# A hybrid decoder block: attention by token rows, and a turn moved in the DeltaNet stage

## The chip, the cores and the metric

The kernel runs on the 8 cores of one Trainium2 chip. Each core computes one of the 8 batch rows (4096 tokens of 1024 features) with the full weights, and no core talks to another. The metric is the device time of the slowest core in microseconds. TensorE is called PE, VectorE DVE, ScalarE ACT, GpSimd POOL, and SyncE, which here only issues transfers, SP.

## The reference

One layer, float32 in and out, for x of 4096 x 1024 a core:

```python
h = rms_norm(x, norm1_w)
proj = h @ w_in            # q,k,v,z of mixer A (8 heads x 128), beta, decay,
                           # q,k,v of mixer B (3 groups x 4 heads x 128), gates A and B
# mixer A: causal conv of width 4 + SiLU on q,k,v; q,k l2-normalised; gated delta rule:
#   S_t = a_t (I - b_t k_t k_t^T) S_{t-1} + b_t k_t v_t^T ;  o_t = S_t^T q_t
o_a = rms_norm(o, dn_norm_w) * silu(z);   y_a = o_a @ w_proj_a
# mixer B: rotary on the first 32 of 128 head dims of q and k
for gi, (window, dil) in enumerate(((128, 1), (512, 4), (2048, 16))):
    # query t attends t - j*dil, j = 0..128
    s = q k^T * 128**-0.5;  m = max(s);  p = exp(s - m);  den = sum(p)
    out[gi], lse[gi] = (p / den) @ v, m + log(den)
alpha = softmax(stack(lse), axis=groups)
y_b = sum(alpha * out, groups) @ w_proj_b
x = x + (sigmoid(ga) * y_a + sigmoid(gb) * y_b) @ w_out
x = x + (silu(g) * u) @ w_down  where g, u = split(rms_norm(x, norm2_w) @ w_gate_up)
return rms_norm(x, final_norm_w)
```

## The kernel before

The program has six stages with a barrier between them (`phase_end`): norm, decay, delta (mixer A), attention (mixer B), merge, feed-forward. Every engine has its own function for each stage, with an order of instructions that is fixed in the code; semaphores join them. The normed and transposed activations hT (bf16) stay in SBUF until the feed-forward. The helper `Q.wait_ge` puts a wait in front of the next instruction of its engine; since an engine works in order, whatever stands behind a waiting instruction waits too.

**Delta.** 32 units (4 head pairs x 8 blocks of 512 tokens) pass through a pipeline of periods p with 20 slots each. In period p PE does the projections, convolutions and gates of unit p (`pe_delta_dense`, a list `FILLS` of 15 fills over two PSUM banks), the matrix inversion steps of units p-1 and p-2 (`pe_delta_chunk`), and the recurrence of unit p-3 (`pe_delta_rec`). At the end of the recurrence, in slot 16 to 18, DVE and POOL norm and gate the output (`on`), and in slot 19 PE transposes it (semaphore onT); DVE scales it into `ob` in slot 0 of the next period, and SP stores it to oaT_d.

**Attention.** 12 heads in turn (`HEADS`), feature-major. While PE does the 32 query blocks of head i, it also projects q, k and v of head i+1 (`pe_attn_dense`, 24 fills of 512 columns over two banks). The rotary part is a 32x32 matmul, two DVE products on 32 partitions, one of which reads the projection bank, and a POOL sum. Scores are keys x queries (128x256, one matmul), ACT takes the exponential without a maximum, DVE multiplies with a 0/1 mask, PE multiplies with v and with ones for the denominators. Numerators and denominators of the three groups of a head slot are added in SBUF (`num`, `den`, 4096 wide); after the third group DVE takes the reciprocal of `den` in one instruction (`rcp` in `dve_attn`) and stores the normed rows transposed to obT_d through two buffers `obs`. SP only stores these blocks.

**Merge.** For each of 8 blocks of 512 tokens and 8 column blocks: 28 matmuls of 512 columns (gates A and B, projections A and B), sigmoids on ACT, two products on DVE, a sum on POOL (`mg`). Then the output projection of the block's four token tiles, 64 matmuls, and the residual. SP loads x and oaT, obT and stores x1 through two buffers `x3`. POOL first issues 33 weight loads (`pool_merge`) and then works off its sums.

The lines on which the prediction's steps touch the old order:

```python
    elif g == 19:                                    # pe_delta_rec
        q.wait_ge(S["on"], u + 1)
        ...
    rcp(q, k.den, k.den).then_inc(S["rden"], 1)      # dve_attn, after a third group
```

Of the kernel before, what the change touches and what calls it, by code (L numbers as in the profile page):

```python
# [166 lines left out]
def build_program():  # L167
# [23 lines left out]
    k.c_cos = din("c_cos", [32, T])  # L191
    k.c_sin = din("c_sin", [32, T])
    k.c_pm = din("c_pm", [32, 32])
# [3 lines left out]
    k.obT_d = nc.dram_tensor("obT_d", [4, 128, T], BF16, kind="Internal").ap()  # L197
# [327 lines left out]
def dve_decay(k, q):  # L525
# [26 lines left out]
FILLS = (("p", 1, 0), ("p", 1, 1), ("c", 1, 0), ("p", 0, 0), ("c", 1, 1), ("p", 0, 1), ("c", 0, 0), ("p", 2, 0),  # L552
         ("c", 0, 1), ("p", 2, 1), ("st", 0, 0), ("c", 2, 0), ("z", 0, 0), ("c", 2, 1), ("z", 1, 0))
FUNITS = {"p": 8, "c": 4, "st": 1, "z": 8}
NF = len(FILLS)
TOTAL = sum(FUNITS[f[0]] for f in FILLS)

# [14 lines left out]
IDX = {f: i for i, f in enumerate(FILLS)}  # L572

# [9 lines left out]
def fill_free(k, f):  # L583

    u, i = divmod(f, NF)
    kind = FILLS[i][0]
    if kind == "p":
        return k.S["raw"], raw_count(u, i)
    if kind == "st":
        return k.S["st"], u + 1  # L590
    return k.S["silu"], silu_count(u, i)
# [16 lines left out]
LAST = NU + 3  # L608
# [50 lines left out]
def pe_delta_dense(k, q):  # L659

    S = k.S
    for u in range(NU):
        hp, b, h0, t0 = unit(u)
        for i, (kind, ti, hh) in enumerate(FILLS):
            f = u * NF + i
# [14 lines left out]
            elif kind == "c":  # L680
# [9 lines left out]
                ins.then_inc(S["fill"], 1)  # L690
                yield
# [23 lines left out]
def pe_delta_chunk(k, q, u, g):  # L715
# [19 lines left out]
    if g == 0:  # L735
# [5 lines left out]
        ins.then_inc(S["kT"], 1)  # L741
    elif g == 1:
# [3 lines left out]
        ins.then_inc(S["kk"], 1)  # L746
    elif g == 2:
# [4 lines left out]
        ins.then_inc(S["vT"], 1)  # L752
    elif g == 3:
# [4 lines left out]
        ins.then_inc(S["qk"], 1)  # L758
    elif g == 4:
# [4 lines left out]
        ins.then_inc(S["ipT"], 1)  # L764
    elif g < 17:
        lv, half = divmod(g - 5, 2)
        za = Z[lv % 2]
        if half == 0:
# [7 lines left out]
            ins.then_inc(S["nr%d" % z], 1)  # L776
        else:
# [3 lines left out]
            ins.then_inc(S["nz%d" % z], 1)  # L781
    elif g == 17:
# [3 lines left out]
        ins.then_inc(S["wTm"], 1)  # L786
    elif g == 18:
# [3 lines left out]
        ins.then_inc(S["um"], 1)  # L791


def pe_delta_rec(k, q, u, g):
# [14 lines left out]
    elif g < 16 and g % 4 == 2:  # L809
# [5 lines left out]
        if c == 0:  # L815
            q.wait_ge(S["ob"], u)
# [8 lines left out]
    elif g == 19:  # L825
        q.wait_ge(S["on"], u + 1)
        q.wait_ge(S["os"], 2 * u + 2)
        for j in range(8):
            o = (j % 2) * 512 + (j // 2) * 128
            ins = tr(q, O.bitcast(BF16)[:, o:o + 128], k.on[:, j, :], k.ident_b[:])  # L830
        ins.then_inc(S["onT"], 1)


def pe_delta(k, q):
    dense = pe_delta_dense(k, q)
    for p in range(LAST):
        for g in range(SLOTS):
            n = (g + 1) * TOTAL // SLOTS - g * TOTAL // SLOTS if p < NU else 0
            u, step = chunk_step(p, g)
# [12 lines left out]
def act_delta(k, q):  # L852
    S = k.S
    for p in range(LAST):
        for g in range(SLOTS):
            u, step = chunk_step(p, g)
            if u is not None:
                pz = u % 2
                z, v6 = u % 2, 6 * (u // 2)
                Y = ybank(k, u)  # L860
                Y3 = Y.rearrange("p (a b) -> p a b", a=8)
                if step == 4:
                    q.wait_ge(S["ipT"], u + 1)
# [328 lines left out]
def afill_slot(i):  # L1192

    for j in range(32):
        if (j + 1) * AUNITS // 32 >= (i + 1) * 8:
            return j
# [717 lines left out]
```

## Time and profile before

| | us |
|---|---|
| median of 2 runs (4274.99 and 4321.75) | 4298.37 |
| the profiled execution, its own time | 4272.9 |
| span of the page's core | 4268.8 |
| span of the core whose trace is read below | 4270.4 |
| spans of all 8 cores | 4242.6 to 4270.4 |
| mean granted TensorE clock of the cores | 0.926 to 0.931 |

Over the page's span PE is busy 80%, DVE 44%, ACT 33%, POOL 25%. The chain of work that ended last is 56% PE, 20% DVE, 8% ACT, 6% DMA. The profile lists durations per instruction and, for an engine's idle time, what ended it; shares over the whole span mix stages with different limits, so the stages are read one by one. The clock is given as a share of 2.4 GHz; its two levels are 2.4 and 1.2 GHz.

### The profile page before, as it was taken

To read this page: it belongs to the slowest core of one execution; us is meant where nothing else is said; L and a number is where in the kernel's file an instruction comes from. 1 tells how busy PE (TensorE), PEld (TensorE's weight loads), DVE (VectorE), ACT (ScalarE), POOL (GpSimd) and SP (SyncE) were. 2 spreads that over 40 slices of the span, in tenths; PEclk is the share of its full clock that TensorE was granted. 3 is DMA by queue.
4 is the path that set the end of the run, shared out by engine and by line. 5 is a ranking of instruction groups with operands and counts; after the bars stand their busy time and mean duration, and the time that the engine had idled before them with its cause. 6 is when DMAs were issued, how large, how long until landed. Compare 5 with 4: busy or idle time off the path is not lost.

```text
span 4268.8 us, 58019 instructions; the slowest of 8 cores (4242.6 to 4270.4 us)
## 1 busy us (share of the span) xinstructions
PE 3408.5 (80%) x23838; PEld 1864.8 (44%) x23838; DVE 1878.3 (44%) x2804; ACT 1401.2 (33%) x2269; POOL 1054.2 (25%) x946
## 2 busy tenths in 40 slices
PE   3888888888885778586785854788795999999999
PEld 3555555555553344253443432333342444444444
DVE  5466666666665354646455561222122222222212
ACT  5555555565553232232321321111111112111111
POOL 1445446445442322222221203111110000000000
PEclk9999999999997999898997967899997999999999
DMA  6212112012110101010101009221318543535341
GB/s 181 45 24 43 36 31 45 27 31 46 31 23 18 21 8 16 12 14 8 18 8 18 8 1 137 94 69 60 104 40 181 104 105 82 106 89 93 104 69 69
DMA packets 211575, 237.03 MB, mean 56 GB/s; under 512 B 75312, under 2 KB 174256, under 8 KB 211248
## 3 DMA queue, kind: packets, MB, share of 16 engines
q0 software_dynamic: 138432, 79.31, 14.4%
q1 hardware_dynamic: 72880, 154.02, 12.0%
q8 instruction: 188, 3.08, 0.3%
q14 instruction: 75, 0.61, 0.1%
HBM read 266.27 MB, written 46.33 MB: 73 GB/s over the span
## 4 chain that ended last, share of the span: by engine, by line
PE 56%; DVE 20%; ACT 8%; DMA 6%; issue 6%; POOL 4%; SPq 0%; DVEq 0%; POOLq 0%; ACTq 0%
PE ps L53 54%; DVE arena L73 13%; ACT arena L61 4%; DVE arena L83 3%; POOL arena L73 3%; DVE arena L87 2%; ACT arena L65 2%; PE ps L57 2%; DMA x_d<-arena 2%; ACT L61 2%; DMA arena<-x 1%; DMA arena<-w_out 1%; DMA arena<-x_d 1%; DVE arena L1015 1%; POOL arena L101 1%
## 5 line engine op out<-in xcount | busy, mean ns | idle before, releaser
L53 PE MATMUL ps<-arena 128*128 128x512 bf16 (+4 forms) x21102 | 3280.5, 312 | 619.0 <-DVE arena L73 404.0
L53 PEld LDWEIGHTS ps<-arena 128*128 128x128 bf16 (+1 forms) x21102 | 1705.3, 104 | 2106.4 <-DVE arena L73 422.4
L73 DVE TENSOR_TENSOR arena<-ps,arena 32x512 f32<-32x512 f32 (+4 forms) x976 | 741.8, 771 | 1434.2 <-PE ps L53 1179.6
L73 POOL TENSOR_TENSOR arena<-arena 128x1024 f32<-128x1024 f32 (+3 forms) x544 | 760.5, 1404 | 1714.1 <-DVE arena L73 1306.0
L61 ACT ACTIVATE arena<-ps 128x512 f32<-128x512 f32 (+4 forms) x947 | 470.0, 502 | 1629.1 <-PE ps L53 1628.7
L65 ACT CAST arena<-ps 128x512 bf16<-128x512 f32 (+1 forms) x736 | 531.6, 735 | 541.8 <-PE ps L53 540.4
L73 DVE TENSOR_TENSOR arena<-arena,ps 128x1024 bf16<-128x1024 bf16 (+2 forms) x448 | 413.5, 942 | 185.5 <-PE ps L53 185.0
L73 DVE TENSOR_TENSOR arena<-arena 128x256 bf16<-128x256 bf16 (+6 forms) x579 | 262.9, 462 | 495.7 <-ACT arena L61 427.6
L57 PE MATMUL ps<-ident_b,arena 128*128 128x128 bf16 x1536 | 155.6, 262 | 218.9 <-DVE arena L83 113.2
L61 ACT ACTIVATE arena<-arena 128x1024 bf16<-128x1024 f32 (+2 forms) x167 | 171.7, 1029 | 467.8 <-DVE arena L73 452.1
L101 POOL DMA_DIRECT2D arena<-w_gate_up x48 | 42.0, 882 | 898.0 <-PE ps L53 874.6
L57 PEld LDWEIGHTS ps<-ident_b,arena 128*128 128x128 bf16 x1536 | 126.2, 119 | 266.0 <-issue 171.8
L65 ACT COPY arena<-ps 128x512 f32<-128x512 f32 (+2 forms) x180 | 139.3, 774 | 172.2 <-PE ps L57 148.7
L95 POOL TENSOR_SCALAR_AFFINE_SELECT arena<-arena 128x1024 f32<-128x1024 f32 x64 | 80.4, 1256 | 247.7 <-DVE arena L73 245.4
L83 DVE SCALAR_TENSOR_TENSOR arena<-arena,stat 128x1024 bf16<-128x1024 f32 (+1 forms) x96 | 123.1, 1283 | 33.1 <-DMA arena<-x_d 30.8
L101 POOL DMA_DIRECT2D arena<-w_in x69 | 63.0, 926 | 221.7 <-SPq L259 124.9
L61 ACT ACT_TABLE_LOAD x78 | 100.1, 1283 | 48.2 <-SPq L259 43.7
L87 DVE RECIPROCAL arena<-arena 128x8 f32<-128x8 f32 (+1 forms) x36 | 109.5, 3042 | 0.4
L53 PE MATMUL ps<-arena,ones_b 128*128 128x128 bf16 x684 | 108.1, 232 | 0.0
L83 DVE SCALAR_TENSOR_TENSOR arena<-arena,ps 128x128 f32<-128x128 f32 x256 | 76.5, 340 | 5.5 <-PE ps L53 5.5
L1015 DVE TENSOR_REDUCE arena<-arena 128x8 f32<-128x1024 f32 x32 | 39.0, 1220 | 68.7 <-ACT arena L61 68.7
L69 DVE CAST arena<-arena 128x256 bf16<-128x256 f32 x128 | 57.1, 446 | 12.9
(34 smaller groups left out, 359.7 us busy)
## 6 DMA issues: line engine op xcount, KB each, us to landing
arena<-w_gate_up POOLq DMA_DIRECT2D x40, 1024.0 KB, 13.9
arena<-x SPq DMA_DIRECT2D x64, 512.0 KB, 5.7
arena<-x_d SPq DMA_DIRECT2D x64, 512.0 KB, 3.6
arena<-gcT_d SPq DMA_DIRECT2D x32, 512.0 KB, 5.3
x_d<-arena SPq DMA_DIRECT2D x32, 512.0 KB, 4.9
out<-arena SPq DMA_DIRECT2D x32, 512.0 KB, 2.6
arena<-w_in POOLq DMA_DIRECT2D x52, 256.0 KB, 8.0
arena<-w_in POOLq DMA_DIRECT2D x16, 512.0 KB, 6.5
```

What stands on the lines that cost most here:

```text
L53: return q.on(q.e.matmul(out, lhsT=lhsT, rhs=rhs, start=start, stop=stop))
L57: return q.on(q.e.transpose(out=out, in_=in_, identity=ident))
L61: return q.on(q.e.activation(out=out, in_=in_, func=func, **kw))
L65: return q.on(q.e.copy(out=out, in_=in_))
L69: return q.on(q.e.tensor_copy(out=out, in_=in_))
L73: return q.on(q.e.tensor_tensor(out=out, in0=in0, in1=in1, op=op))
L83: return q.on(q.e.scalar_tensor_tensor(out=out, in0=in0, scalar=scalar, in1=in1, op0=op0, op1=op1))
L87: return q.on(q.e.reciprocal(out=out, in_=in_))
L95: return q.on(q.e.affine_select(out=out, in_=in_, pattern=[[0, nb], [1, w]], compare_op=op, fill=fill, base=0, channel_multiplier=-1))
L101: return q.e.dma_start(out=out, in_=in_)
L1015: q.on(q.e.tensor_reduce(out=sm[:, 8, :], in_=k.osq, axis=mybir.AxisListType.X, op=ALU.add)).then_inc(S["ss"], 1)
```

## The change

**Delta.** The eight transposes of `on` become a fill `ot` of the dense list, one period later (`BACK` = 4), in a projection bank; PE's slot 19 is empty. DVE's `ob` moves from slot 0 to the fill's slot, behind that slot's step work. PE's 19 step semaphores become one for each of the two step banks (`ystep`).

**Attention.** Rewritten by token rows: queries on the partitions, two heads at once, 6 head pairs and groups (`ASTEPS`) x 32 query blocks = 192 steps w. q, k and v of a pair are projected in 48 blocks F of 512 tokens into a ring of 12 (six fills each, `PACE` spreads them over the steps). The 32 rotary rows of a block are gathered by SBUF copies into 128 partitions, rotated by POOL and copied back. Each step has scores, mask add, row maximum, exponential with the maximum as bias, four transposes, and the product with v and a column of ones. The rows of output (bf16), maximum and denominator go to a DRAM tensor o_d through three tiles `ot`.

**Merge.** PE joins the three groups: for each token tile DVE and ACT compute the weights from maxima and denominators, POOL builds scaled identities, PE multiplies the rows with them, which also turns them, and ACT copies the result to `obt`. Sigmoid becomes (1 + tanh(x/2))/2. In the feed-forward only semaphore names change.

```diff
-FILLS = (("p", 1, 0), ("p", 1, 1), ("c", 1, 0), ("p", 0, 0), ("c", 1, 1), ("p", 0, 1), ...
+FILLS = (("p", 1, 0), ("p", 1, 1), ("c", 1, 0), ("p", 0, 0), ("ot", 0, 0), ("c", 1, 1), ("p", 0, 1), ...
...
+            elif kind == "ot":                                   # pe_delta_dense
+                q.wait_ge(S["on"], u - BACK + 1)
+                for j in range(8):
+                    o = (j % 2) * 512 + (j // 2) * 128
+                    ins = tr(q, D_.bitcast(BF16)[:, o:o + 128], k.on[:, j, :], k.ident_b[:])
+                ins.then_inc(S["fill"], 1)
...
+            if 0 <= u < NU and g == FSLOT[OT]:                   # dve_delta, behind the slot's step
+                q.wait_ge(S["fill"], f + 1)
+                ts(q, f2(k.ob), bank(k, f % 2).bitcast(BF16), k.dnwh[:, 0:1], None, ALU.mult)...
...
+PACE = ((4, 0), (20, 56), (28, 96), (44, 152), (48, 170))
...
+    for w in range(-2, NW):                                      # pe_attn
+        n = units_by(w) - units_by(w - 1) ...
+        if w + 2 < NW:
+            scores(w + 2)
+        for _ in range(n // 3):
+            next(dense)
+        if 0 <= w + 1 < NW:
+            turn(w + 1)
+        for _ in range(n // 3):
+            next(dense)
+        if w >= 0:
+            values(w)
+        for _ in range(n - 2 * (n // 3)):
+            next(dense)
...
+    for w in range(-10, NW):                                     # act_attn
+        if 0 <= w + 2 < NW:
+            expo(w + 2)                                          # two ACTIVATE Exp 128x256
+        if w >= 0:
+            q.wait_ge(S["pv"], w + 1)
+            acopy(q, k.ot[w % 3]..., bank(k, 6 + w % 2)...).then_inc(S["ocn"], 1)
+        for f in range(48 * NF6):                                # then the fills of this step
+            if EVAC[f] != w:
+                continue
...
+    for w in range(-2, NW):                                      # dve_attn
+        u = w + 2
+        if u < NW:
+            q.wait_ge(S["s"], u + 1)
+            q.wait_ge(S["ex"], u - 1)
+            if u >= 3:
+                q.wait_ge(S["od%d" % (u % 3)], 16 * (u // 3))
+            tt(q, k.Sm[u % 2]..., bank(k, 2 + u % 2)..., bc_mid(k.amask[:, lo:256], 2), ALU.add)...
+            q.on(q.e.tensor_reduce(out=otf(k, u)[:, 0:2], in_=k.Sm[u % 2][:, :, lo:256], ..., op=ALU.max))...
+            ts(q, k.nb[:, u % 2, :], otf(k, u)[:, 0:2], -ASCALE, None, ALU.mult).then_inc(S["nb"], 1)
+        u = w + 1                                                # copy of the turned weights, waits pT
...
+        u = w
+        if u >= 0:
+            q.wait_ge(S["pv"], u + 1)
+            q.wait_ge(S["ocn"], u + 1)
+            cpy(q, otf(k, u)[:, 2:4], ov[:, :, 128]).then_inc(S["oc"], 1)
...
+    def rope(F):                                                 # pool_attn
+        q.wait_ge(S["rg%d" % r], 224 * (F // 2 + 1))
+        tt(q, k.rt1, k.R[r], k.cs[r][:, 0, :], ALU.mult)
+        tt(q, k.rt2, k.Rs[r], k.cs[r][:, 1, :], ALU.mult).then_inc(S["rt"], 1)
+        tt(q, k.Ro[r], k.rt1, k.rt2, ALU.add).then_inc(S["rop"], 1)
...
+    def gather(F):                                               # sp_attn
+        q.wait_ge(S["qkc"], 4 * F + 4)
+        for n in range(4):
+            dma(q, k.R[r][32 * n:32 * n + 32, :], k.aqk[0:32, n, sl])...
+            dma(q, k.Rs[r][32 * n:32 * n + 16, :], k.aqk[16:32, n, sl])...
+            dma(q, k.Rs[r][32 * n + 16:32 * n + 32, :], k.aqk[0:16, n, sl])...
...
+    for w in range(-10, NW + 1):                                 # sp_attn; tables: two loads of 256 KB
+        if w >= 1:
+            u = w - 1
+            q.wait_ge(S["oc"], u + 1)
+            dma(q, bass.AP(k.o_d.tensor, ...), k.ot[u % 3]).then_inc(S["od%d" % (u % 3)], 16)
+        for F in range(48):
+            if GSLOT[F] + 2 == w:
+                scatter(F)                                       # four copies, waits rop
+        for F in range(48):
+            if GSLOT[F] == w:
+                gather(F)
+                if F + 1 < 48:
+                    tables(F + 1)
...
+    for t in range(4):                                           # pool_merge, behind 33 weight loads
+        join(t)                                                  # two tt of 768 elements each
...
+    for t in range(4):                                           # pe_merge, ahead of the first columns
+        join(t)                                                  # 12 matmuls, waits jd and oj
...
+            if b < 7:                                            # pe_merge, output projection of a tile
+                join(4 * b + 4 + tt_)
...
-            act(q, k.sga[n % 2], bank(k, o_), AF.Sigmoid).then_inc(S["sg"], 1)
+            act(q, k.sga[n % 2], bank(k, o_), AF.Tanh, scale=0.5).then_inc(S["sg"], 1)
...
+    def jload(t):                                                # sp_merge, rows of one tile, 405 KB
+        q.wait_ge(S["jm"], 2 * (t - 2))
+        dma(q, k.oj[t % 3], k.o_d[:, t * 128:(t + 1) * 128, :].rearrange("g p c -> p g c"))...
```

GSLOT[F] is the step in which ACT evacuates the fourth fill of block F.

## Rows read from the trace of the kernel before

**Rows 1.** Windows: length, busy us (instructions) of PE, PEld, DVE, ACT, POOL, PE clock, DMA, GB/s

```profile
92.00:1385.40 1293.40, 1073.19 (x9984) 703.57 (x9984) 816.88 (x1224) 712.51 (x929) 624.83 (x560) 0.93 0.19 34
1385.40:2575.70 1190.30, 823.46 (x6552) 464.39 (x6552) 621.38 (x964) 320.34 (x705) 274.89 (x230) 0.89 0.11 13
2575.70:3228.20 652.50, 519.17 (x2304) 228.37 (x2304) 131.13 (x192) 114.68 (x193) 109.06 (x97) 0.91 0.37 86
...
1300.00:1385.00 85.00, 40.21 (x380) 30.98 (x378) 49.81 (x81) 24.43 (x29) 16.17 (x10) 0.67 0.04 13
```

**Rows 2.** Waits of the attention stage: who waited for whom, total us, times, longest

```profile
PE ps L53 <- DVE arena L73: 313.2, 264, 37.8
...
DVE arena L73 <- DMA obT_d<-arena: 18.2, 14, 1.9
...
PE ps L53 <- DMA arena<-w_in: 17.1, 1, 17.1
```

**Rows 3.** Groups of the attention stage by form: count, busy us, mean ns, idle before

```profile
L65 ACT CAST arena<-ps 128x512 bf16<-128x512 f32 x288 | 169.1, 587 | 215.7 <-PE ps L53 215.1
...
L61 ACT ACTIVATE arena<-ps 128x256 bf16<-128x256 f32 x300 | 115.1, 387 | 518.7 <-PE ps L53 518.7
...
L87 DVE RECIPROCAL arena<-arena 128x4096 f32<-128x4096 f32 x4 | 103.0, 25754 | 0.4
```

**Rows 4.** Timeline behind the first reciprocal: start, us, engine, line

```profile
1743.28 1.29 DVE L73 TENSOR_TENSOR arena<-arena 128x512 bf16<-128x512 f32 x2
1744.05 3.00 SPq L101 DMA_DIRECT2D obT_d<-arena  x3
1745.96 0.69 DVE L73 TENSOR_TENSOR arena<-arena 128x512 bf16<-128x512 f32 x1 [1.38 <-DMA obT_d<-arena]
```

**Rows 5.** Group of the merge stage by form, the columns of rows 3

```profile
L73 DVE TENSOR_TENSOR arena<-ps,arena 128x512 f32<-128x512 f32 x192 | 131.1, 691 | 520.8 <-PE ps L53 398.1 <-DMA arena<-x 101.7 <-POOL arena L73 14.9
```

**Rows 6.** Groups of the delta stage by form, the columns of rows 3

```profile
L73 POOL TENSOR_TENSOR arena<-arena 128x1024 f32<-128x1024 f32 x96 | 188.1, 1970 | 53.4 <-ACT arena L61 53.3
...
L73 POOL TENSOR_TENSOR arena<-arena 128x512 bf16<-128x512 bf16 x128 | 146.5, 1145 | 313.0 <-ACT arena L61 312.9
...
L1015 DVE TENSOR_REDUCE arena<-arena 128x8 f32<-128x1024 f32 x32 | 39.0, 1220 | 69.3 <-ACT arena L61 69.3
...
L78 DVE TENSOR_SCALAR arena<-ps,arena 128x1024 bf16<-128x1024 bf16 x32 | 23.8, 743 | 3.8 <-PE ps L57 3.8
...
L79 DVE TENSOR_SCALAR arena<-ps 128x8 f32<-128x8 f32 x64 | 7.5, 159 | 46.2 <-PE ps L53 46.1
```

**Rows 7.** Timeline of SP's queue, decay stage: first and last of four pitches

```profile
69.60 0.42 SPq L101 DMA_DIRECT2D arena<-c_tri  x1
...
71.50 0.42 SPq L101 DMA_DIRECT2D arena<-dt_bias  x1
```

**Rows 8.** Timeline of one delta period, PE and DVE

```profile
615.81 1.01 PE L57 MATMUL ps<-ident_b,arena 128*128 128x128 bf16 x8 [2.05 <-DVE arena L73]
...
629.51 2.29 DVE L73 TENSOR_TENSOR arena<-arena 128x1024 bf16<-128x1024 bf16 x2
...
632.90 0.93 PE L53 MATMUL ps<-arena 128*128 128x128 bf16 x5 [0.97 <-DVE arena L69]
```

**Rows 9.** Timeline of the merge stage: its start and first output projection

```profile
2605.43 7.97 PE L53 MATMUL ps<-arena 128*128 128x512 bf16 x28 [69.30 <-DMA arena<-w_proj_b]
...
2614.85 6.22 PE L53 MATMUL ps<-arena 128*128 128x512 bf16 x28 [1.45 <-DMA arena<-w_proj_b]
...
2634.55 0.92 POOL L101 DMA_DIRECT2D arena<-w_out  x1
...
2671.75 13.97 PE L53 MATMUL ps<-arena 128*128 128x512 bf16 x64 [3.05 <-DMA arena<-w_out]
...
2698.18 2.31 PE L53 MATMUL ps<-arena 128*128 128x512 bf16 x5 [12.46 <-DVE arena L73]
```

**Rows 10.** Timeline of 27 small matmuls in the attention stage

```profile
1528.11 1.72 PE L53 MATMUL ps<-arena 128*128 128x256 bf16 x27
```

More of the change, by code:

```diff
@@ L572, with fnum, fill_at @@
 IDX = {f: i for i, f in enumerate(FILLS)}
+OT = IDX[("ot", 0, 0)]
+def fnum(p, i):
+    if p >= NU:
+        return NU * NF - BACK + p - NU
+    return p * NF + i - min(p, BACK) - (1 if p < BACK and i > OT else 0)
+def fill_at(f):
+    for p in range(f // NF, NU + BACK):
+        if p >= NU:
+            if fnum(p, OT) == f:
+                return p, OT
+            continue
+        for i in range(NF):
+            if not (i == OT and p < BACK) and fnum(p, i) == f:
+                return p, i
 def raw_count(u, i):
@@ new lines, with astep, aslot, acols @@
+ASTEPS = [(pr, gi) for pr in range(2) for gi in range(3)]
+NW = 6 * 32
+NRING = 12
+LEAD = 4
+NF6 = 6
+ASCALE = 128.0 ** -0.5
+def astep(i):
+    pr, gi = ASTEPS[i]
+    return pr, gi, GROUPS[gi][1]
+def aslot(i, b):
+    return (8 * i + b) % NRING
+def acols(i, j):
+    d = astep(i)[2]
+    if d == 1:
+        return aslot(i, j // 4) * 512 + (j % 4) * 128, 1
+    if d == 4:
+        return aslot(i, j // 4) * 512 + j % 4, 4
+    return aslot(i, 4 * (j // 16)) * 512 + j % 16, 16
+def atok(i, j):
+    d = astep(i)[2]
+    if d == 1:
+        return 128 * j
+    if d == 4:
+        return 512 * (j // 4) + j % 4
+    return 2048 * (j // 16) + j % 16
@@ L1335, in act_attn, with expo @@
 def act_attn(k, q):
     S = k.S
-    scale = 128.0 ** -0.5
-    def fills(i, j):
-        s = i % 2
-        for n, (kind, b, ti) in enumerate(AFILLS):
-            if j is not None and AFSLOT[n] != j:
+    def expo(w):
+        i, j = divmod(w, 32)
+        lo = 128 if j < astep(i)[2] else 0
+        q.wait_ge(S["nb"], w + 1)
+        q.wait_ge(S["pT"], w - 1)
+        for h in range(2):
+            ins = act(q, k.P[w % 2][:, h, lo:256], k.Sm[w % 2][:, h, lo:256], AF.Exp, scale=ASCALE,
+                      bias=k.nb[:, w % 2, h:h + 1])
+        ins.then_inc(S["ex"], 1)
@@ L1491 @@
+    for r in range(3):
+        q.wait_ge(S["od%d" % r], 16 * (NW // 3))
 LD0 = 64
@@ L1569, in pe_merge, with weight, evac @@
                 ins.then_inc(S["mo"], 1)
+            if b < 7:
+                if tt_ == 0:
+                    q.wait_ge(S["sg"], 16 * b + 16)
+                    q.wait_ge(S["m2"], 8 * b + 8)
+                join(4 * b + 4 + tt_)
 def act_merge(k, q):
     S = k.S
+    def weight(b):
+        q.wait_ge(S["ja"], b + 1)
+        act(q, f2(k.js[:, 2:5, :]), f2(k.js[:, 2:5, :]), AF.Exp, scale=ASCALE).then_inc(S["jx"], 1)
+    def evac(t):
+        q.wait_ge(S["jm"], 2 * t + 2)
+        if t >= 4:
+            q.wait_ge(S["mf"], 32 * (t // 4))
+        acopy(q, k.obt[:, :, (t % 4) * 128:(t % 4 + 1) * 128],
+              bank(k, 4 + t % 4).rearrange("p (a b) -> p a b", a=4)).then_inc(S["je"], 1)
+    weight(0)
+    for t in range(4):
+        evac(t)
     for b in range(8):
@@ L1637, in sp_merge @@
     xload(1)
+    for t in range(3, 7):
+        jload(t)
     for ti in range(32):
+        if ti % 4 == 0 and ti // 4 < 7:
+            sload(ti // 4 + 1)
         q.wait_ge(S["x1"], 2 * ti + 2)
```

682 lines of the change are left out of this document (359 added, 323 removed).

## The prediction

> **What bounds the kernel now.** I read the stages first, by windows [rows 1]. Norm and decay end at 92 us, the delta stage at 1385.4, attention at 2575.7, merge at 3228.2; the feed-forward takes the rest. The change touches the middle three: 1293.4, 1190.3 and 652.5 us. In the delta stage PE is busy for 1073 of 1293 us and sets the pace. In attention PE is busy for 823 of 1190 us. The waits say why [rows 2]: PE stood 313.2 us for DVE in 264 waits, the longest 37.8 us. That longest one is a reciprocal over 128x4096, 25.75 us, four times [rows 3], behind which PE finds nothing to do; the others are rotary products on 32 partitions that hold a projection bank. A new attention could therefore gain at most what separates 1190 us from PE's work. So the question for each stage is which wait ends last there afterwards.
>
> **Attention: the PE work stays, 1190 us no longer does.** Projections are the same columns. Where nothing is waited for, 28 matmuls of 512 columns take 6.22 us less the drain of the last [rows 9], 0.216 us each. In the changed kernel one of 48 ring blocks is 32 matmuls of 512 columns and 32 of 256, 10.4 us; 48 are 499 us. Each of the 192 steps (two heads) adds 12 small matmuls; 27 of these took 1.72 us, mostly 128 columns [rows 10], so 0.72 us, 138 us in all. PE alone would need about 640 us, at the stage's granted 0.89 about 720. Gone are the rotary matmuls, the reciprocals (103 us) and the 32-partition products.
>
> What takes their place is a **closed loop through a store**. At step w DVE handles the maxima of step w+2, which it writes into the output tile ot[(w+2) mod 3]; that tile held step w-1. So DVE's first instruction waits for the store of w-1 to land. That store is issued by SP only after DVE's own last instruction of step w-1 (the copy that raises oc). The three tiles thus give no slack at all: two steps are used up by the lead of the maxima, and the third by the store. Behind the waiting add stand, on DVE, reduce, scale, the copy of the turned weights and oc; behind those ACT's exponentials and its output copy, which comes after expo(w+2) in ACT's order and which oc(w) waits for. One step therefore costs, end of oc to end of oc:
> - end of a DVE write, SP issue, landing, next DVE start: SP's issue at 1744.05 is 0.08 us after the end of the first of two writes (0.69 us from 1743.28), and 1745.96 is the start after landing [rows 4]: 1.99 us. The store here is half as large (67 KB against 128 KB); I keep the value. Bounds 1.6 and 2.3.
> - the mask add, 128x512 from PSUM: 0.69 [rows 5].
> - the row maximum over 512: a 1024 reduce took 1.22 [rows 6], half and a little, 0.65.
> - the scale by 2 columns: 0.16, as the 128x8 op [rows 6].
> - two exponentials and the output copy on ACT, each 128x256: 3 x 0.39 [rows 3] = 1.17. Overlap could save 0.2.
> - oc, a copy of two columns: 0.16.
> - four hand-overs at 0.05: 0.2. The bounds are 0.1 and 0.7.
>
> Sum 5.0 us a step, bounds 4.5 and 5.6. The DVE copy of turned weights (0.45) lies beside the exponentials; PE's 3.7 us a step (13.7 units of 0.216 and 0.72) and ACT's 1.7 evacuations at 0.59 lie beside the rest. 191 steps x 5.0 = 955 us (860 to 1070).
>
> **The gathers sit in the same queue.** In one step per ring block SP issues, after store w-1, twelve gather copies and two table loads, and only then reaches store w. SP's pitch is (71.50 - 69.60)/4 = 0.475 us for small copies of several shapes [rows 7]; 14 x 0.475 = 6.6 us. It starts only after ACT has evacuated the block's fourth fill, which comes after the output copy of that step: 0.59, half the time two, say 0.6 after oc was due. Store w then lands behind 512 KB of tables, about 0.8 us more. 8.0 us per block, bounds 6 and 11 (copies of 32 partitions could issue at 0.4, or the queue could hold SP back). Four blocks are in the prologue, so 44 x 8.0 = 352 us (264 to 484). The four scatter copies (1.9 us) fit between two stores and cost nothing; were the rotary work on POOL late they would delay a store too. That work is 3 x 1.15 [rows 6] = 3.5 us, and has a whole step.
>
> **Prologue.** Weights 17 us, as PE's wait for them now [rows 2], though they are twice as wide, then four blocks in SP's row: 5.7 gather, 2.0 landing, 3.5 POOL, 1.9 scatter, 13 each, 52; with the first fills 9: 78 us (70 to 90). Drain 3. Attention: 955 + 352 + 78 + 3 = 1388 us, against 1190.3: **+198**. All bounds low it is 1197, all high 1647.
>
> A page of the Trainium skill speaks against the gather term: "DMA: Bandwidth & Descriptors", section "Issuing engines are not separate DMA queues", says that an issue on a sequencer is usually small against the DMA itself. By that rule the term would be nearly nothing. [rows 7] say 0.475 us for each issue, and fourteen of them outlast one landing three times, so the sum goes by the row; by the rule it would be 4206 us instead of the 4470 below.
>
> **Delta stage.** The turn of the output leaves slot 19, where PE stood for `on`: 2.05 us in the period shown [rows 8], one period of 37.6. It goes into a projection bank in slot 6 of the next period; the eight transposes cost PE the same there. What is late next: DVE now runs `ob`, 0.74 for 128x1024 from PSUM [rows 6], behind qd and Z0 (629.51 for 2.29 [rows 8]); the fill two further on, whose turn by the count of units would come at about 630.7, waits for it until 632.6, which takes in the 0.97 that PE now stands at 632 for the recurrence [rows 8]. Net at that place -0.7 (1.2 later, 0.5 of it the moved transposes). 2.05 - 0.7 = 1.35 for 29 full periods, 39 us; in the tail two joints lose about 3 us each: **-45**, bounds -75 (the whole wait) and +10. Merged step semaphores order the same instructions; their cover is PE, and dropping a wait saves at most an issue.
>
> **Merge stage.** Joins add 12 matmuls a tile, 0.72 us, 32 tiles. From the second block on they stand in the output projection, after which PE waits 12.46 us for x to come in [rows 9]: hidden, and 2.9 us exposed if that wait were gone. Twelve DVE operations of some 0.17 and one ACT exponential a block lie beside 6.04 us of matmuls per column block; cost nothing. The reloads for the joins share SP with x: some 1.5 us for each of 7 blocks, 10 us (0 to 40). The start is on the path: PE's first instruction now is join 0, which needs POOL, and POOL issues 33 weight loads first, the last at 2634.55 [rows 9] where PE began at 2605.43. The eight diagonal builds of 768 elements lie between 1.15 for 512 and 1.97 for the 1024 form; 1.75 x 8 = 14 us. With 5 us for the added loads PE begins its columns at about 2655, needs 224 x 0.216 = 48.4 and some 2 for the last sum, and is at the output projection at 2706, not 2671.75: 34 us (15 to 50). Merge: **+44**.
>
> **Sum.** The profiled execution took 4272.9 us (4270.4 span in the core read). 4272.9 + 198 - 45 + 44 = **4470 us**. The median of the runs shown is 4298.4, 0.6% above that execution; I forecast from the execution. About 2%, 86 us, is what a measurement of this kernel can tell from no change.
>
> **Rivals.**
> - *The loop does not close: PE sets the pace.* If the store of w-1 has landed before DVE gets there, a step costs PE's 3.7 us, and attention is about 720 + 80 = 800 us: 4272.9 - 390 - 1 = 3882, faster. It decides as soon as landing and SP's issue take less than the rest of a step. For it: 313 us of DVE waits go. Against it: the program order above, and 1.99 us in [rows 4]. 4%.
> - *The gather issues cost little.* Blocks then cost 8.0 - 6.0 = 2.0 us each: 4470 - 264 = 4206, within 2%. Against it [rows 7]. It is the rule of the page named above. 5%.
> - *Every bound near its low end* (4.5 a step, 6.2 a block, start +20): attention 1215, delta -60, merge +25: 4272.9 + 25 - 60 + 25 = 4263; with one or two of them nearer the middle up to 4380. 9%.
> - *The clock falls with the gaps.* PE would be busy half of attention; at the delta tail, 47% busy, the granted clock was 0.67 [rows 1]. At 1.2 GHz a block's PE work is 2 x 12.9 = 25.8 us, as much as its 3.5 steps and gather (25.5). Then turns and fills come late and add 2 to 3 us a block: 4570 to 4600. 12%.
> - *The forecast*: 70%, 4390 to 4560.
>
> Faster over 2%: 0.05. Within 2%: 0.12. Slower: 0.83. The range takes the forecast's spread, the clock case and the top of the low case: 4370 to 4590.
>
> **What would show it.** Right: DVE waits about 190 times for a store to o_d, near 2 us each, and some 44 times 8 to 10 us; the step is near 5.0 us late in the stage where no gathers remain; PE busy near 50% there; fourteen SP issues in a row at 0.475; PE's columns in merge starting some 50 us later than now; no PE wait of 2 us for `on`. Wrong: PE busy over 80% in attention, SP issues of 0.1 us, or stores that land while DVE is still at its copies.

## The result, and the profile after

| | us |
|---|---|
| median after, 11 runs (4520.56 to 4833.45) | 4634.52 |
| median before beside them, 10 runs (4274.64 to 4668.97) | 4387.29 |
| ratio after to before, with its 95% interval | 1.0546 (1.0489 to 1.0604) |
| the profiled execution after, its own time | 4521.3 |
| span of the core read below, and spans of all 8 | 4519.7; 4484.8 to 4519.7 |

The change made the kernel 5.5% slower. The two medians also hold executions in which the cores of a die show a lower granted clock; the ratio leaves these out. The profiled executions took 4521.3 against 4272.9 us, 248.4 more, where the sum of the prediction had 197.

First the stages, by windows of the changed kernel (columns as in [rows 1]): delta, attention, merge, feed-forward, and a stretch near the end of attention.

```profile
95.20:1315.20 1220.00, 1034.23 (x9984) 676.67 (x9984) 801.05 (x1224) 709.58 (x929) 621.22 (x560) 0.97 0.24 36
1315.20:2792.60 1477.40, 808.27 (x5124) 493.25 (x5124) 362.93 (x960) 363.67 (x865) 185.78 (x163) 0.77 0.19 46
2792.60:3483.40 690.80, 543.13 (x2688) 252.56 (x2688) 151.63 (x304) 132.74 (x233) 201.88 (x162) 0.89 0.43 94
3483.40:4519.70 1036.30, 943.50 (x4480) 431.97 (x4480) 251.28 (x337) 192.29 (x314) 43.42 (x49) 0.97 0.48 100
2700.00:2790.00 90.00, 34.21 (x208) 22.27 (x208) 36.60 (x96) 22.14 (x59) 0.00 (x0) 0.50 0.05 15
```

Against [rows 1]: norm and decay +3, delta 1220.0 for 1293.4 (-73), attention 1477.4 for 1190.3 (+287), merge 690.8 for 652.5 (+38), feed-forward 1036.3 for 1042.2 (-6). Attention alone decides. PE is busy in it for 808 of 1477 us, 55%, at a granted clock of 0.77 where it was busy for 823 us at 0.89 before: less work than before, and nearly half of the stage spent waiting.

Who it waits for, by the waits of the attention stage (waiting engine, releaser, total us, times, longest):

```profile
DVE arena L73 <- DMA o_d<-arena: 811.3, 175, 22.0
PE ps L53 <- ACT arena L65: 540.9, 117, 22.4
```

DVE's mask add waits 175 times for a store to o_d, 811 us in all. PE's 541 us are, by the order of the code, the same wait further down the chain (add, maximum, exponential, then the fills and copies on ACT); with six tiles, below, they are 101.9.

The timeline of the changed kernel shows an ordinary step and then one with a gather (start, us, engine, line, idle before):

```profile
1999.69 0.69 DVE L73 TENSOR_TENSOR arena<-ps,arena 128x512 f32<-128x512 f32 x1 [1.69 <-DMA o_d<-arena]
2000.42 0.69 DVE L1475 TENSOR_REDUCE arena<-arena 128x2 f32<-128x512 f32 x1
...
2001.40 0.91 ACT L61 ACTIVATE arena<-arena 128x256 bf16<-128x256 f32 x2 [3.10 <-DVE arena L78]
2002.22 0.84 ACT L65 CAST arena<-ps 128x256 bf16<-128x256 f32 x2
...
2002.60 0.16 DVE L69 COPY arena<-ps 128x2 f32<-128x2 f32 x1 [1.10 <-ACT arena L65]
...
2004.44 0.69 DVE L73 TENSOR_TENSOR arena<-ps,arena 128x512 f32<-128x512 f32 x1 [1.68 <-DMA o_d<-arena]
...
2007.63 0.16 DVE L69 COPY arena<-ps 128x2 f32<-128x2 f32 x1 [1.25 <-ACT arena L65]
...
2008.16 7.30 SPq L101 DMA_DIRECT2D arena<-arena  x12
...
2015.56 0.51 SPq L101 DMA_DIRECT2D arena<-c_cos  x1
2016.11 0.43 SPq L101 DMA_DIRECT2D arena<-c_sin  x1
2016.64 6.17 SPq L101 DMA_DIRECT2D o_d<-arena  x2
...
2019.34 0.69 DVE L73 TENSOR_TENSOR arena<-ps,arena 128x512 f32<-128x512 f32 x1 [11.55 <-DMA o_d<-arena]
```

An ordinary step goes from add to add, 1999.69 to 2004.44: 4.75 us. Of it 1.68 is the time from the end of DVE's last copy to the add: SP's issue and the store's landing. In the gather step DVE's last copy ends at 2007.79. SP is in its twelve copies from 2008.16 to 2015.56 (7.4), in the tables to 2016.64 (1.1), only then issues the store, and the add starts 2.70 later. Together 11.55 instead of 1.68, and the step is 14.90 us long. Over the whole stage, taking the intervals from one row maximum on DVE to the next, the 44 that hold a gather behind the prologue have a mean of 15.21 us, 10.45 above an ordinary step, 460 us in all. Of the other intervals behind the first long one (25.0 us), four take 9.0 to 10.7 us; the remaining 140 have a mean of 4.78. Most of these take 4.75 to 4.9; those whose mask add covers 256 columns instead of 512 take 4.0, and some take 5.0 to 5.9.

The start of merge, timeline of the changed kernel:

```profile
2832.38 0.88 POOL L101 DMA_DIRECT2D arena<-w_in  x1 [17.64 <-issue]
...
2850.68 0.91 POOL L101 DMA_DIRECT2D arena<-w_out  x1
2851.58 11.49 POOL L73 TENSOR_TENSOR arena<-ident_b,arena 128x768 bf16<-128x768 bf16 x8
...
2853.15 0.82 PE L53 MATMUL ps<-arena 128*128 128x128 bf16 x6 [63.42 <-POOL arena L73]
...
2868.68 51.35 PE L53 MATMUL ps<-arena 128*128 128x128 bf16 x236 [7.59 <-DMA arena<-o_d]
```

PE stands until POOL has issued its last weight load (2850.68) and built the first diagonal, then once more for the fourth tile's rows. The column blocks, which began 30 us into this stage before [rows 1, 9], now begin 76 us into it.

### The profile page after: what moved, and what is told of

It reads as the page before. It is cut to its first block, busy times and chain, and to the rows that moved or that the text cites. A ratio compares the mean times of both kernels' runs of the same rounds, so it can differ in the third digit from the quotient of the medians.

```text
span 4519.7 us, 57577 instructions; the slowest of 8 cores (4484.8 to 4519.7 us)
## 1 busy us (share of the span) xinstructions
PE 3371.6 (75%) x22794; PEld 1887.5 (42%) x22794; DVE 1623.9 (36%) x2912; ACT 1461.6 (32%) x2468; POOL 1054.6 (23%) x943
## 4 chain that ended last, share of the span: by engine, by line
PE 43%; DVE 14%; DMA 13%; ACT 12%; SPq 9%; issue 5%; POOL 4%; DVEq 0%; ACTq 0%; POOLq 0%
PE ps L53 42%; SPq L101 9%; DMA o_d<-arena 7%; DVE arena L73 6%; ACT arena L61 5%; ACT arena L65 4%; POOL arena L73 3%; DVE arena L83 3%; DVE arena L1475 2%; DMA x_d<-arena 2%; ACT L61 2%; PE ps L57 2%; DVE arena L78 1%; DMA arena<-x 1%; DMA arena<-w_in 1%
## 5 line engine op out<-in xcount | busy, mean ns | idle before, releaser
L53 PE MATMUL ps<-arena 128*128 128x512 bf16 (+3 forms) x20058 | 3239.8, 321 | 878.1 <-ACT arena L65 556.3
L53 PEld LDWEIGHTS ps<-arena 128*128 128x128 bf16 x20058 | 1715.9, 103 | 2249.7 <-ACT arena L65 575.0
L73 POOL TENSOR_TENSOR arena<-arena 128x512 bf16<-128x512 bf16 (+4 forms) x496 | 677.8, 1377 | 2015.5 <-DMA arena<-arena 1185.2
L73 DVE TENSOR_TENSOR arena<-ps,arena 128x512 f32<-128x512 f32 (+3 forms) x592 | 480.0, 815 | 1676.6 <-PE ps L53 851.8
L61 ACT ACTIVATE arena<-arena 128x256 bf16<-128x256 f32 (+5 forms) x559 | 339.9, 641 | 1434.4 <-DVE arena L78 1045.8
L65 ACT CAST arena<-ps 128x512 bf16<-128x512 f32 (+2 forms) x960 | 588.6, 655 | 557.5 <-PE ps L53 553.3
L61 ACT ACTIVATE arena<-ps 128x512 f32<-128x512 f32 (+2 forms) x563 | 333.1, 598 | 835.9 <-PE ps L53 835.5
L73 DVE TENSOR_TENSOR arena<-arena,ps 128x1024 bf16<-128x1024 bf16 (+1 forms) x320 | 283.1, 894 | 153.4 <-PE ps L53 153.2
L83 DVE SCALAR_TENSOR_TENSOR arena<-arena,ps 128x128 f32<-128x128 f32 (+1 forms) x384 | 164.4, 456 | 364.0 <-PE ps L53 358.2
L73 DVE TENSOR_TENSOR arena<-arena 128x8 f32<-128x8 f32 (+4 forms) x267 | 139.2, 546 | 75.4 <-POOL arena L73 42.3
## 6 DMA issues: line engine op xcount, KB each, us to landing
arena<-w_in POOLq DMA_DIRECT2D x34, 512.0 KB, 10.2
```

Source lines behind the costliest of these rows:

```text
L53: return q.on(q.e.matmul(out, lhsT=lhsT, rhs=rhs, start=start, stop=stop))
L61: return q.on(q.e.activation(out=out, in_=in_, func=func, **kw))
L65: return q.on(q.e.copy(out=out, in_=in_))
L73: return q.on(q.e.tensor_tensor(out=out, in0=in0, in1=in1, op=op))
L83: return q.on(q.e.scalar_tensor_tensor(out=out, in0=in0, scalar=scalar, in1=in1, op0=op0, op1=op1))
```

## The experiments

Each starts from the changed kernel, unless it says otherwise. Stage times are read on one core, with the same borders as above: attention was 1477.4 us, merge 690.8. They come from one execution each, so differences of a few us mean nothing; a ratio is given where the kernel was timed several times beside the one before.

### Four output tiles instead of three

```diff
-    k.ot = [A.alloc((132,), F32) for _ in range(3)]
+    k.ot = [A.alloc((132,), F32) for _ in range(4)]
...
-            if u >= 3:
-                q.wait_ge(S["od%d" % (u % 3)], 16 * (u // 3))
+            if u >= NOT:                              # NOT = 4, and one more semaphore in ODS
+                q.wait_ge(S[ODS[u % NOT][0]], ODS[u % NOT][1] + 16 * (u // NOT))
```

> The changed kernel with four output tiles ot instead of three; nothing else. Theory (the loop through the store sets the step): the store waited for is then a whole step older, the 1.7 us wait of DVE for it goes in ordinary steps, the 4.76 us step falls to what PE wants at its clock, 3.9 to 4.2 us, and each of the 44 gather steps loses about 5 us instead of 10. Attention about 91 + 191 x 4.1 + 44 x 5 = 1094 us instead of 1477, the whole about 4140. Rival (PE and its evacuations bound the step anyway, at the low clock of 0.77): steps stay at 4.6 to 4.8, and only half of the gather loss goes; attention about 1220, the whole about 4260.

Attention took 1217 us, and the core that was read 4257, at a granted clock of 0.91 (other cores, at 0.83, took up to 4499). The total is the rival's, but not by its reason: many ordinary steps opened, as the theory had it. The timeline of this kernel, DVE only, and DVE's wait for the store over the stage:

```profile
1913.73 0.69 DVE L73 TENSOR_TENSOR arena<-ps,arena 128x512 f32<-128x512 f32 x1 [8.96 <-DMA o_d<-arena]
...
1921.54 0.69 DVE L73 TENSOR_TENSOR arena<-ps,arena 128x512 f32<-128x512 f32 x1 [1.69 <-PE ps L53]
...
1924.89 0.69 DVE L73 TENSOR_TENSOR arena<-ps,arena 128x512 f32<-128x512 f32 x1 [0.28 <-PE ps L53]
...
1928.46 0.69 DVE L73 TENSOR_TENSOR arena<-ps,arena 128x512 f32<-128x512 f32 x1 [0.51 <-PE ps L53]
```

```profile
DVE arena L73 <- DMA o_d<-arena: 412.9, 48, 18.1
```

From 1921.54 on the steps are 3.35 and 3.57 us and the releaser is PE. One tile more takes the store out of the steps shown. But at 1913.73 DVE still waited 8.96 us: one step of slack, 3.5 us, does not cover a queue that is held for 8.5. The waits for o_d fell from 175 to 48 and from 811 to 413 us. Over the stage the 44 intervals with a gather fell from a mean of 15.21 to 12.06 us (139 us in all), the others behind the first long one from 4.91 to 4.13 (118 us, some 0.8 each, less than the steps shown let one expect). The theory's total missed by 123 us because it took the gathers' cost as halved: a gather step still cost 7.9 us more than the others, where it had 5. So the loop and the gathers are two costs.

### Six output tiles

The same edit with six tiles and three more semaphores.

> The changed kernel with six output tiles. Theory: three steps of slack, 12 us, are more than the 10.8 us that a gather holds the store up, so the gather loss goes too, though SP still issues every copy: attention about 91 + 783 + 20 = 900 us, the whole about 3945. Rival (PE and evacuations bound): steps 4.6 to 4.8 without gather loss, attention about 1000, the whole about 4050. A third view (the gathers' own landing is what blocks): the gather loss would stay at 44 x 6 or more, attention above 1150.

Windows and waits of this kernel's attention stage:

```profile
1309.20:2210.40 901.20, 719.12 (x5124) 470.10 (x5124) 370.62 (x960) 363.24 (x865) 186.73 (x163) 0.91 0.32 75
```

```profile
DVE arena L73 <- PE ps L53: 200.8, 110, 61.1
...
DVE arena L73 <- DMA o_d<-arena: 122.2, 36, 9.9
```

901 us for the theory's 900, 576 us less than with three tiles, and 3934.6 us on the core (4012.91 is the run's slowest core). With three more steps between a tile's uses a store may be some 11 us late. Nothing in the SP queue was changed: the same twelve copies and two tables cost little once nobody waits for the store behind them. This run shows the closed loop: the number of tiles is all that was changed.

### The gathers and tables issued by POOL

Three tiles; the functions `gather` and `tables` move from SP's list to POOL's, ahead of the rotation.

> The changed kernel with three tiles, but the twelve gather copies and two table loads of each block are issued by POOL instead of SP; the stores and scatters stay on SP. Theory (the gather loss is SP's issue time ahead of the store): it nearly goes, while the step stays at 4.76: attention about 91 + 909 + 30 = 1030, the whole about 4075. Were it the transfers themselves or their landing, the loss would stay: attention 1400 or more. Risk: POOL issues at about 0.9 us, 12.6 us a block and 3.7 of rotary work, near the 16.7 us of a block; then some us a block come back.

The theory missed by 208 us: attention took 1238, not 1030. Timeline of POOL, SP and DVE in this kernel:

```profile
1910.72 5.87 POOL L101 DMA_DIRECT2D arena<-arena  x12 [17.80 <-ACT arena L65]
...
1917.90 3.71 POOL L73 TENSOR_TENSOR arena<-arena 128x512 f32<-128x512 bf16 x3 [0.21 <-DMA arena<-arena]
...
1921.68 2.37 SPq L101 DMA_DIRECT2D arena<-arena  x4
1924.14 14.79 SPq L101 DMA_DIRECT2D o_d<-arena  x4
...
1925.95 0.69 DVE L73 TENSOR_TENSOR arena<-ps,arena 128x512 f32<-128x512 f32 x1 [6.50 <-DMA o_d<-arena]
```

SP no longer issues gathers, and the steps that were 10.45 us too long are gone. But SP now reaches the scatter of this block while POOL is still rotating. It waits there until 1921.6, issues four copies (2.4 us), and only then the store on which DVE stands 6.50 us. The prediction had named this ("were the rotary work on POOL late they would delay a store too") and priced it at nothing. 43 intervals are longer than 8.5 us, with a mean of 10.2: 5.4 above an ordinary step, 233 us in place of 460. A wait in this in-order queue held the store up as the issues had.

### The delta part alone

The kernel before with the changed delta stage, its other stages as they were.

> The kernel before, with the changed delta stage alone (turn moved to a projection bank one period later, merged step semaphores). Theory: the delta stage takes about 1220 us as in the changed kernel, 73 less than before, since PE no longer stands for the normed output; the whole about 4200. Rival (the gain came with another clock, or is lost where DVE's scaling stands in slot 6): 1250 to 1290 us.

All eight cores of this execution show a granted clock of 0.853 to 0.876 over their span, where the kernel before has 0.93, so its time says little. Its delta stage says more: 1220.4 to 1223.9 us on four cores, whose granted clock in the stage was 0.96 or 0.97, and 1288 to 1306 us on the other four, at 0.81 to 0.84. On the first four it is the theory's 1220. The same kernel again:

> The same kernel as e4 (the kernel before with the changed delta stage alone), timed over rounds, since the execution of e4 had PE at the low clock nearly throughout. Theory: delta stage 1220 us as in the changed kernel, 73 less than before, ratio to before 0.983. Rival (the two kernels' delta stages differ by the clock they were granted, not by the moved turn): 1270 to 1300 us where the clock is the same as before's 0.93, ratio 0.995 to 1.0.

The ratio to the kernel before is 0.9827 (0.9784 to 0.9869), where 0.983 was expected: the changed delta stage makes the kernel faster by 1.7% (1.3 to 2.2), about 73 us. Its delta stage, by windows:

```profile
93.60:1315.20 1221.60, 1035.69 (x9984) 677.76 (x9984) 801.12 (x1224) 708.67 (x929) 621.20 (x561) 0.97 0.21 36
```

That is the changed kernel's row again, and so is its granted clock of 0.97. The delta part gives the same with either attention, and attention and merge lose some 322 us (249 + 73, a difference; no run has them alone). The rival is not refuted as it was put: it spoke of a stage at the clock of before, 0.93, and the stage does not run at that clock. How the 73 us divide between waits and clock is worked out below; the edit also merges PE's step semaphores, and what that alone does was not run.

### The gathers spread over the steps

Three tiles; at most six issues of copies or tables stand between two stores, the scatter comes three steps after the last gather copy, the rotation moves two steps later, and PACE gets one more entry so that the fills come more evenly.

```diff
-        for F in range(48):
-            if GSLOT[F] == w:
-                gather(F)
-                ...
+        for what, F, m in SPPLAN.get(w, ()):       # at most 6 issues a step, a scatter counts 4
+            if what == "g":
+                gather(F, [m])                     # one of the twelve copies
+            ...
```

> The changed kernel with three tiles and every copy still issued by SP, but the twelve gather copies, the tables and the four scatters of a block are spread over the steps, at most six issues behind one store (up to ten where a scatter falls in), from one step after the evacuation on; the pace list is moved a little so that no block comes late. Theory (the gather loss is issue time between two stores, beyond the 4.2 us that a step leaves SP free): six issues of 0.61 us are 3.7 us and cost nothing, scatters cost 1 to 2 us a block; attention about 91 + 909 + 60 = 1060 us instead of 1477, the whole about 4110. Rival (the copies cost by their transfers, or by their number wherever they stand): attention stays above 1350.

Attention took 1076 us (1060 expected), 401 less, and the core that was read 4119.6. SP's timeline in this kernel, then DVE's wait for the store over the stage:

```profile
1894.90 4.48 SPq L101 DMA_DIRECT2D arena<-arena  x6
1900.69 0.33 SPq L101 DMA_DIRECT2D o_d<-arena  x1
1901.06 3.59 SPq L101 DMA_DIRECT2D arena<-arena  x6
1905.45 0.33 SPq L101 DMA_DIRECT2D o_d<-arena  x1
```

```profile
DVE arena L73 <- DMA o_d<-arena: 379.4, 171, 21.8
```

Six copies take 3.59 us and fit into the 4.76 between two stores. Every copy is still issued by SP, and the loop is still closed: DVE waited 171 times, 379 us in all. What the spreading took away is most of the wait that stood above an ordinary step; the share of the PACE entry in it was not separated. So the gathers' cost goes while the loop stays, and with four tiles the loop had opened in the steps without a gather while most of the gathers' cost stayed.

### Eight copies instead of twelve

The two copies of 16 rows that fill Rs with the halves swapped become one copy of 32 rows; the swap is thus left out, and the rotation is not the reference's.

```diff
-            dma(q, k.Rs[r][32 * n:32 * n + 16, :], k.aqk[16:32, n, sl])...
-            dma(q, k.Rs[r][32 * n + 16:32 * n + 32, :], k.aqk[0:16, n, sl])...
+            dma(q, k.Rs[r][32 * n:32 * n + 32, :], k.aqk[0:32, n, sl])...
```

> The changed kernel with eight gather copies a block instead of twelve: the two half copies of 16 partitions for the swapped rows are one of 32 rows, unswapped, so the rotation is wrong. Bytes are the same. Theory (SP pays per issue, 0.61 us): four issues less in each of 44 gather steps, 2.4 us each, 107 us; attention about 1370 us, the whole about 4410. Rival (SP's pitch follows the bytes or the partitions): issues of 32 partitions take longer, the gather keeps its 7.3 us and attention its 1477.

Attention took 1356 us (1370 expected), 121 less. SP's timeline in this kernel:

```profile
1909.97 4.84 SPq L101 DMA_DIRECT2D arena<-arena  x8
1914.90 0.51 SPq L101 DMA_DIRECT2D arena<-c_cos  x1
1915.46 0.43 SPq L101 DMA_DIRECT2D arena<-c_sin  x1
1915.98 6.40 SPq L101 DMA_DIRECT2D o_d<-arena  x2
```

Eight copies take 4.84 us, 0.61 each as twelve do, and the 44 gather intervals fall from a mean of 15.21 to 12.80 us: 2.41 for four copies, 106 us in all. Each copy costs what its issue takes, 0.6 us, on the path. The bytes did not change: the rows copied into Rs are as many as before. Ten of the other 15 us are in the first long step, 14.9 for 25.0 us.

### Six tiles, and the joins' diagonals earlier in POOL's queue

```diff
+        if cc == 3:                                # pool_merge, inside the 33 weight loads
+            for t in range(3):
+                join(t)
+        if cc == 5:
+            join(3)
```

> Six output tiles as in e2, and in the merge stage POOL builds the first block's diagonals behind the loads of the fourth and sixth column blocks instead of behind all 33 loads. Theory (in the changed kernel PE's columns began 76 us into the merge stage because the joins queued behind the loads, POOL's own queue standing still for 22 us between them): the columns begin about 40 us in, the output projection some 25 to 30 us earlier, since the weights then set the pace. The whole about 3920 us, ratio to before about 0.92. Rival (the start is bound by the transfers that all land in that stretch): no more than 5 us gained over e2.

Ratio to the kernel before 0.9192 (0.9163 to 0.922). Attention took 903 us; merge fell from 691 to 669, 22 us where 25 to 30 were expected, and the column blocks began 48 us into the stage instead of 76. What was left, by the timeline of this kernel:

```profile
2263.63 0.82 PE L53 MATMUL ps<-arena 128*128 128x128 bf16 x6 [21.64 <-POOL arena L73]
```

The fourth tile's diagonals stand behind the sixth column block's loads, and PE waits 21.64 us for them. Putting all four behind the fourth block was not tried.

### All three edits together

Six tiles, joins early, gathers spread (with the PACE entry that goes with them).

> All three remedies together: six output tiles, the first joins built early in the merge stage, and the gathers spread over the steps. Theory (with six tiles the stores have slack enough, and what is left is PE with its projections and evacuations): spreading adds nothing, attention stays near 900 us, the whole at 3930, ratio to before 0.92. Rival (holds of 8.5 us on SP still cost 1 to 2 us a block with six tiles): attention 820 to 860 us, the whole 3860 to 3890.

The rival was right: attention took 829 us and the core 3853.7, where the theory had 900. Windows and waits of this kernel's attention stage:

```profile
1313.00:2141.60 828.60, 692.65 (x5038) 458.76 (x5124) 379.10 (x960) 360.80 (x865) 187.36 (x163) 0.93 0.35 82
```

```profile
DVE arena L73 <- PE ps L53: 233.8, 139, 63.1
```

DVE's wait for o_d is no longer among the first; it waits for PE's scores 139 times, and PE is busy for 84% of the stage. So with six tiles the gathers' place in the queue had still cost up to 74 us (903 to 829), most likely at the 36 waits where the slack of three steps had not been enough; the PACE entry may hold a part of it. The median of five executions is 3905.2 us (3855.3 to 4150.0), that of seven of the kernel before beside it 4282.0 (4273.1 to 4713.3); the two lowest, 3855.3 and 4273.1, are a tenth apart. This is the best version found, faster than both kernels.

### Only the tables issued by POOL

Three tiles, gathers on SP as in the changed kernel; `tables(F + 1)` moves behind the rotation of block F on POOL.

> The changed kernel with three tiles and the twelve gather copies on SP, but the two table loads of each block issued by POOL behind its rotary work, with semaphores of their own, so that they stand neither in SP's queue nor right ahead of the store. It splits the 10.1 us that a gather step is longer. Theory: the two issues (1.1 us) and the store's later landing behind 512 KB (0.8 to 1.0 us) go, about 2 us in each of 44 steps, 88 us; attention about 1390 us, the whole about 4435. Rival (the store lands late for another reason, the copies in flight ahead of it): only the issues go, 48 us, attention about 1430.

Attention took 1410 us, the run 4464.8: between the theory (1390) and the rival (1430), and nearer to neither. SP's and DVE's timeline in this kernel:

```profile
2011.04 7.30 SPq L101 DMA_DIRECT2D arena<-arena  x12
2018.44 5.50 SPq L101 DMA_DIRECT2D o_d<-arena  x2
...
2020.25 0.69 DVE L73 TENSOR_TENSOR arena<-ps,arena 128x512 f32<-128x512 f32 x1 [9.63 <-DMA o_d<-arena]
```

The store is issued right behind the twelve copies and is there 1.81 us later, not 2.70. The 44 gather intervals fall to a mean of 13.18 us, 2.0 less: 1.1 for the two issues, 0.9 for landing ahead of the tables. That is 89 us; the stage gained 67, since more of the other steps are now 5.0 us and longer (their mean rose from 4.78 to 4.99, 29 us). That the tables, now landing there, are the reason was not tested.

## Why the prediction missed, point by point

The direction, the stage and the mechanism were right, and the two rivals that ended elsewhere are refuted for this kernel. The time was not: the profiled execution took 4521.3, 51 us above the 4470 forecast, and the median, at 4634.5, lies above the range of 4370 to 4590. Two steps of the prediction failed.

**The step that failed is the size of the gather term: 8.0 us a block, where 10.45 was measured**, 460 us instead of 352. Its parts were the right ones. The issue pitch was taken from four small loads, 0.475 us [rows 7]; copies within SBUF took 0.61 each and the tables 0.54, 8.5 us for 6.6, which alone is 84 of the 108. In the gather step shown above the landing behind the tables was 1.0 us over an ordinary one (0.8 forecast), the gather started 0.4 behind DVE's copy (0.6 forecast), and that copy came 0.3 later than in an ordinary step: 10.15 in all. The mean is 0.3 higher, which was not broken down. 10.45 lay near the top of the bounds, 6 to 11.

**The second is the step from one execution to the median.** The forecast was made from the profiled execution, with no term for the distance of the median, which in the two runs before was 25.5 us (4298.4 to 4272.9). After the change it was 113 us (4634.5 to 4521.3), and this carries the median out of the range.

**The total hides errors that offset each other.** Attention came 89 us above its forecast (gathers +108, loop -46, prologue +14, the rest +13), delta 28 and merge 6 below, the untouched stages 3 below: 52 on the core that was read. That the profiled execution lay within 1.2% of 4470 is in part luck.

**The step of the loop**: 5.0 forecast, 4.76 measured; 191 x 4.76 = 909 us, 46 below. The way from DVE's last copy over SP's issue to the landing was 1.69 us for 1.99 [rows 4], and that is the whole difference; the other parts came as taken: the add 0.69, the maximum 0.69, the scale 0.17, two exponentials and the output copy 1.2. The store is half as large as the row's; whether that is why it landed sooner was not tested. Two small slips of the working changed nothing: the parts' own bounds add up to 4.3 and 5.8, not 4.5 and 5.6, and 12 of 27 matmuls in 1.72 us [rows 10] are 0.76 us, not 0.72.

**The prologue**: 78 forecast, 92 to the first store: the first gather is issued 31 us into the stage (26 forecast), and the four blocks take 15 us each (13 forecast). The rest of attention's sum, 1477.4 - 92 - 909 - 460 = 16 us, is mainly four steps of 9.0 to 10.7 us, 19 us above ordinary ones. What holds these four was not looked into. The first long step, 25.0 us, lies in the prologue.

**Delta**: -45 forecast, -73 measured, and the reason is half another. The waits of PE in the two kernels' delta stages:

```profile
PE ps L57 <- DVE arena L73: 89.3, 33, 7.2
PE ps L53 <- DVE arena L69: 32.0, 34, 1.5
```

```profile
PE ps L53 <- DVE arena L78: 43.8, 28, 1.6
PE ps L53 <- DVE arena L73: 43.1, 43, 6.1
```

The first pair is of before, the second of after. The wait for `on` is gone as forecast, and in its place stands one for `ob`, 1.56 us in each of 28 periods where 1.9 were forecast; of the waits for the recurrence (32.0 us before, the 0.97 of [rows 8]) 7.8 us are left. The wait that went was larger than the 2.05 us taken from one period, 2.6 us in the mean of 32 periods, and yet PE's idle time fell by 220.2 - 185.8 = 34 us only, for 45 forecast, as its other waits for DVE grew from 21.9 to 43.1 us. The other 39 are busy time: 1073.2 us for 9984 matmuls before [rows 1], 1034.2 for the same 9984 after, at a granted clock of 0.97 instead of 0.93, and 0.93/0.97 of 1073.2 is 1029. The prediction had no term for it: it priced waits alone, in a stage whose granted clock was below 1.

**Merge**: +44 forecast, +38 measured. The output projection begins 129.6 us into the stage where it began at 96.1, 34 us later as forecast, but its parts offset each other: the diagonals cost 1.47 us each, not 1.75; POOL's issues ended 59 us into the stage as they had before, so the 5 us for added loads did not come; and PE waited 7.59 us for the fourth tile's rows, which had no term. Of the 10 us for reloads some 5 are left. Between groups of loads POOL stood 3.7, 17.6, 4.0 and 5.0 us.

**The rivals.** *PE sets the pace* is false with three tiles (175 waits for the store). It names what stands behind the loop: the run with all three edits, PE busy for 84% of the stage, took 829 us where that rival had 800. *The gather issues cost little* is false: four copies fewer gave 2.41 us a block. The Trainium skill, "DMA: Bandwidth & Descriptors", section "Issuing engines are not separate DMA queues", calls the sequencer's time for an issue usually small against the DMA itself. For one issue the trace agrees, 0.61 us beside a landing of about 1.7. It does not for the group: twelve copies and two tables, 8.5 us, stood ahead of a store that was waited for. With six tiles, where nothing waited for that store, most of the cost went. *The clock falls with the gaps*: it did, to 0.77 in the stage, but its price, 2 to 3 us a block, is not seen. The last row of the windows above has a clock of 0.50, the level of 1.2 GHz, with no fills left in it, and there it cost nothing: the steps are still 4.76 us, as DVE's adds in the changed kernel show. In the steps with fills DVE waited for PE 14 times behind the first wait, 31.6 us in all; how much of it is the clock's was not separated.

```profile
2711.54 0.69 DVE L73 TENSOR_TENSOR arena<-ps,arena 128x512 f32<-128x512 f32 x1 [1.69 <-DMA o_d<-arena]
...
2716.30 0.69 DVE L73 TENSOR_TENSOR arena<-ps,arena 128x512 f32<-128x512 f32 x1 [1.69 <-DMA o_d<-arena]
```

## What to carry to other kernels

Count the buffers of a store against the steps that its reuse already spends: here two steps of lead and one of store used up three tiles, so each delay of the store went one to one into the time, and three more tiles of 528 bytes a partition gave back 576 us of 1477. In a queue that works in order, a store that somebody waits for must not stand behind setup work: count the issues ahead of it, take their price from a row of the same kind of transfer, and spread them to what fits between two stores. Where an engine's waits are to be removed, look at the granted clock of the stage too, as it may rise with them.

## What the runs showed of the hardware that was not expected

- SP took 0.61 us to issue a copy of 16 or 32 partitions within SBUF (7.30 for twelve, 4.84 for eight), against 0.475 for small loads [rows 7]. POOL issued the same twelve in 5.87 us, 0.49 each.
- A 67 KB store was there 1.7 us after the last write of its tile, and 2.7 us after its issue behind 512 KB of table loads; with the tables elsewhere 1.8.
- In delta the granted clock rose from 0.93 to 0.97 as the regular gap of PE went, in the changed kernel and in the delta part alone, and the same matmuls took 39 us less, more than the 34 by which PE's idle time fell. In attention it fell from 0.89 to 0.77 with the gaps of the new loop, and with six tiles, on the same work, it was 0.91.
- POOL stood up to 17.6 us between two issues of weight loads, with nothing else between them in its queue; the profile names nothing that it waited for.
